# Issuing the stores of staged K and Q tiles from GpSimd instead of SyncE in a hybrid encoder layer

### What is the reference?

```python
p = x @ w_in                     # columns: q | k | v | u | gate_b | gate_c, 512 each
attn = mixed_dilated_attention(q, k, v)          # 8 heads of 64; (window, dilation) =
                                                 # (128,1), (512,4), (2048,16), ALiBi,
                                                 # combined by softmax(lse)
conv = gate_b * conv3_centred(gate_c * u)        # depthwise, width 3
mix = concat(rms(attn) * g_attn, rms(conv) * g_conv) @ w_o
x = LN1(alpha * x + mix)
x = LN2(alpha * x + (silu(x @ w_gate) * (x @ w_up)) @ w_down)   # D = 1024, DFF = 2816
```

### Which lines change?

In the first phase the branch for "st" (the store of one K or Q staging tile) moves from SyncE's walk of the list to GpSimd's. The waits, the addresses and the semaphores are the same; the branches for V's stores ("stv", "stvm") and V's loads ("vl") stay with SyncE.

```diff
@@ GpSimd's walk of P1.tl
                 elif t[0] == "wguc":
                     e.dma_start(out=wgu[t[1]]..., in_=w_gu_d[t[1]]...).then_inc(s_wguc[t[1] % 4], 16)
+                elif t[0] == "st":
+                    p = t[1]
+                    kind, c, n, j, i, b = prods[p]
+                    s, use = P1.st_slot[p]
+                    w.wait_ge(*ev_sem(p))
+                    g0 = c * 4096 + (n - 2) * 512
+                    if kind == "k":
+                        dst = ks[j, :, HALO + g0:HALO + g0 + 512]
+                    else:
+                        dst = qs[j, :, g0:g0 + 512]
+                    e.dma_start(out=dst, in_=st[s]).then_inc(s_st[s], 16)
                 elif t[0] == "conv":
@@ SyncE's walk of P1.tl
                 if t[0] == "p2":
                     tokens(t[1])
-                elif t[0] == "st":
-                    ... (the same ten lines)
                 elif t[0] == "stv":
```

### Where does the old version spend its time?

How to read it: one execution, slowest core, us unless ns; L and a number is a source line. 1 busy time by engine, 2 the same in 40 slices (tenths; PEclk the granted TensorE clock), 3 DMA queues, 4 the chain that set the end, 5 groups by cost and what they waited for, 6 DMA issues and landing times.

```text
span 3195.6 us, 53682 instructions; the slowest of 8 cores (3174.8 to 3195.6 us)
## 1 busy us (share of the span) xinstructions
PE 3086.9 (97%) x18688; PEld 1504.9 (47%) x18688; DVE 1541.7 (48%) x2301; ACT 966.1 (30%) x1277; POOL 1150.7 (36%) x791
## 2 busy tenths in 40 slices
PE   7999999999898879999999999999999999999998
PEld 3445555555455534444444444444444444444443
DVE  2236667676677844344444443343434443434333
ACT  1126677777676611111111111111111111111110
POOL 1302232233255634343442443434424334244230
PEclk9999999999999989999999999999999999999999
DMA  9798787777787763543544435435344354343531
GB/s 191 132 217 193 168 188 175 193 198 191 175 209 186 187 180 99 182 140 109 173 124 145 146 96 182 144 113 165 116 161 138 104 173 145 114 164 108 175 110 68
DMA packets 364181, 493.28 MB, mean 154 GB/s; under 512 B 174224, under 2 KB 288912, under 8 KB 361488
## 3 DMA queue, kind: packets, MB, share of 16 engines
q1 hardware_dynamic: 228224, 355.81, 35.8%
q0 software_dynamic: 53088, 81.33, 13.6%
q10 hardware_dynamic: 82608, 52.71, 6.8%
HBM read 433.19 MB, written 99.61 MB: 167 GB/s over the span
## 4 chain that ended last, share of the span: by engine, by line
PE 89%; DMA 4%; ACT 2%; DVE 2%; issue 2%; SPq 1%; POOL 0%; ACTq 0%; DVEq 0%; POOLq 0%; another core or an unknown queue 0%
PE ps L887 38%; PE ps L899 19%; PE ps L931 13%; PE ps L860 7%; PE ps L989 5%; PE ps L927 3%; PE ps L959 3%; DMA a_Vt<-vs 2%; DMA a_win<-w_in 1%; ACT a_PT L1100 1%; ACT a_acc L1108 1%; DVE a_acc L1353 0%; SPq L1577 0%; PE ps L847 0%; DMA a_st<-w_o 0%
## 5 line engine op out<-in xcount | busy, mean ns | idle before, releaser
L931 PE MATMUL ps<-a_xT,a_win 128*128 128x512 bf16 x2624 | 609.0, 382 | 29.0 <-ACT a_xT L1037 15.5
L887 PE MATMUL ps<-c_x1T,a_win 128*128 128x512 bf16 (+1 forms) x2816 | 620.4, 377 | 0.0
L887 PE MATMUL ps<-c_x1T,c_wr 128*128 128x512 bf16 (+1 forms) x2784 | 613.8, 377 | 0.0
L1031 ACT ACTIVATE c_sg<-ps 128x512 f32<-128x512 f32 x352 | 210.0, 597 | 1251.8 <-PE ps L887 1251.4
L1225 DVE TENSOR_TENSOR c_hTlo<-ps,c_sg 128x512 bf16<-128x512 f32 x320 | 221.1, 691 | 738.1 <-PE ps L887 726.1
L1100 ACT ACTIVATE a_PT<-ps 128x1024 bf16<-128x1024 f32 x384 | 387.3, 1023 | 134.2 <-PE ps L959 118.9
L887 PEld LDWEIGHTS ps<-c_x1T,a_win 128*128 128x128 bf16 x2816 | 273.6, 98 | 326.8
L887 PEld LDWEIGHTS ps<-c_x1T,c_wr 128*128 128x128 bf16 x2784 | 270.6, 98 | 323.0
L931 PEld LDWEIGHTS ps<-a_xT,a_win 128*128 128x128 bf16 x2624 | 251.8, 98 | 314.0 <-issue 45.8
L1343 DVE TENSOR_TENSOR a_PT<-a_PT,a_et 128x1024 bf16<-128x1024 bf16 x384 | 315.4, 835 | 163.8 <-ACT a_PT L1100 160.9
L1427 POOL TENSOR_TENSOR c_sc<-c_sc,mhalf 128x1 f32<-128x1 f32 x128 | 78.9, 616 | 831.5 <-DVE c_sc L1142 830.9
(11 more groups left out here) (123 smaller groups left out, 2870.4 us busy)
## 6 DMA issues: line engine op xcount, KB each, us to landing
a_win<-wgu SPq DMA_DIRECT2D x176, 512.0 KB, 3.6
c_wr<-wgu SPq DMA_DIRECT2D x174, 512.0 KB, 3.7
a_Vt<-vs SPq DMA_DIRECT2D x256, 192.0 KB, 4.1
yo<-c_ob POOLq DMA_DIRECT2D x63, 512.0 KB, 3.8
a_xT<-xt POOLq DMA_DIRECT2D x23, 1026.0 KB, 14.7
a_Kp<-ks ACTq DMA_DIRECT2D x16, 1024.0 KB, 10.1
a_Vt<-vs SPq DMA_DIRECT2D x64, 240.0 KB, 7.1
vs<-a_vst SPq DMA_DIRECT2D x72, 192.0 KB, 8.9
```

Of the source, the lines that this page charges most:

```text
L887: mm = e.matmul(pp[u][:, g, cols], lhsT=wr[wr_slot(gi)][:, g, k, :], rhs=x1T[:, k, cols], start=k == 0, stop=k == 7, skip_group_check=True)
L931: mm = e.matmul(bank(b)[:, 0:4 if i < 0 else 512], lhsT=win[:, cb, k, j * 128:(j + 1) * 128], rhs=rhs, start=k == 0, stop=k == 7, skip_gro ...
L1031: e.activation(out=sg[f % 2][:], in_=pp[u][:, 0, :], func=AF.Silu).then_inc(s_sg, 1)
```

### What were the times without the change?

| | before |
|---|---|
| median of 3 runs | 3201.75 us |
| the profiled execution, its own time | 3197.16 us |
| its span on the slowest core | 3195.6 us |
| TensorE busy | 3086.9 us (97%) |
| VectorE / ScalarE / GpSimd busy | 48% / 30% / 36% |
| TensorE idle until a V tile lands | 16.0 us in all, 7 times |
| loads of x tiles, issue to landing, min/median/max | 10.7 / 14.7 / 59.4 us |

### Faster or slower?

The edit hardly moved the run time (+0.39%).

| | before | after |
|---|---|---|
| median, us | 3200.79 (8 runs) | 3212.05 (8 runs) |
| ratio after/before | | 1.0039, 95% interval 1.0028 to 1.0050 |
| span of the slowest core in the profile, us | 3195.6 | 3203.3 |
| TensorE busy, us | 3086.9 | 3086.1 |

The kernel became slower by 0.39%, about 12 us. TensorE's busy time did not change, so the time went into waiting.

A forecast was written before the change was run, and what follows sets the result against it. The prediction took TensorE, busy 3086.9 of 3195.6 us, as the bound. Its terms, 3201.75 + 25 - 5 + 0, gave about 3221 us; it predicted 3220 us, range 3196 to 3246.

The forecast's parts named there:

- the 25 us of that stop: At the start, TensorE stops at about 54.9 us for a PSUM bank and restarts near 80 us: 25 us lost once.
- The 80 us: At the start, the first K stores land near 80 us, behind an x tile landing at about 78.5 us.
- the sum: Whole kernel: 3201.75 + 25 - 5 + 0 = about 3221 us.
- The 5 us back from a lighter SyncE: TensorE's waits for V tiles, 16.0 us before, shrink as SyncE brings them forward: perhaps 5 us back.
- The allowance of 0 to 10 us for x tiles ahead of stores: Later projected tiles: GpSimd queues about one x tile (14.7 us) per tile ahead of stores, costing 0 to 10 us.
- The rival: Attention part: stores queue behind x and weight casts, 80 us beside the 25, about 3305 us; slower by over 2%: 0.04.

### Why was the prediction nearly right, and what was too large in it?

**The cause was as predicted.** The main cause of the measured slowdown is one stop of TensorE at about 54 us: the first six K stores stand in GpSimd's queue behind five weight loads, an edge tile and two x tiles, so that none of the six staging tiles comes free, VectorE cannot copy the third product of the second K tile out of its PSUM bank (it waits 31.5 us), and the V product that needs this bank cannot begin. The prediction had TensorE stop within the second V tile's products, in the third of four, once, and with nothing to hide it. It stopped there on all eight cores, for 18.5 us in the mean. With the first 16 K and Q stores back on SyncE the stop was gone and the kernel took 0.9982 of the time before (interval 0.9951 to 1.0014); with only the first six on GpSimd it took 1.0060 (1.0045 to 1.0074). With only the first 16 there it took 1.0073 (1.0054 to 1.0091), about 23 us more, which is more than the one stop explains and stays open. With all stores left on GpSimd but its loads issued around them, it took 1.0011 (0.9980 to 1.0042), with no stop on a staging tile.

**The term that was mis-sized is the 25 us of that stop.** It was worked out as 80 minus 54.9 us. TensorE stopped at 53.6 us, close, but restarted at 72.2 us. The 80 us came from the x tile ahead of the stores, which landed 59.4 us after its issue before the change. That time was not a constant. After the change the x tile landed 49.9 us after its issue at 20.93 us, at 70.8 us, and the first store freed its tile at 71.3 us. The traces fit a lighter competition: between 20 and 71 us SyncE's queue moved 2.73 MB before and 0.79 MB after, since the moved stores stood behind the x tile instead of beside it, and since TensorE's stop held back V and Q stores as well; GpSimd's queue moved 6.44 and 7.94 MB. No run parts these two reasons. TensorE also waited about 3.4 us less for weights and x tiles (5.3 to 1.8 us, means of eight cores), a gain that the sum did not have, against about 2 us lost to a lower clock behind the stop, which it did not have either. Together 16.4 us were lost by the first attention matmul.

**The 5 us back from a lighter SyncE were near in size, but not from V tiles alone, and not settled in the total.** The prediction held the waits for V tiles, 16.0 us on the slowest core, to be the one thing that could come forward. On the slowest core of each profile they did fall by 5.1 us, to 10.9 us, but in the mean of the eight cores only by about 2 us (8.0 to 6.0 us). Between 230 and 300 us, where the attention starts, all of TensorE's waits fall by 3.6 us from before to after (7.8 to 4.2 us), and half of this is a wait on a staging tile (1.8 us) that the sum did not have. Beside a kernel with only the first six stores moved, on the same chip, they fall by 5.5 us (9.3 to 3.8), the kernel's median by 3.6 us and the mean span of the cores by 4.0 us (roughly 0 to 8).

**Nothing at the later tiles, as the sum had it.** The allowance of 0 to 10 us for x tiles ahead of stores was not needed: TensorE's waits on staging tiles are 1.8 us both before and after from 300 to 700 us, and 0.7 and 0.8 us from 700 to 1160 us (means of eight cores). The rival, 5 us lost at each of 16 tiles and 3305 us in all, would have needed just these waits.

**The sum** gave about 3221 us (its terms add up to 3221.75), 20 us above before; the median over all runs is 3212.05 us, 11 us above the 3200.79 us of before. Against that, the error is mostly in the stop, 6.5 us too long, and in the 3.4 us of earlier loads. In the later comparison, beside the kernel with six stores moved, the changed kernel took 1.0055 of the time before, about 18 us more (16 us in the mean span of the cores), so the total was 2 to 9 us too high, by the comparison taken.

### What carries over to other kernels?

When an issue of a DMA is moved to another engine, look first at what that engine has already queued when the moved one is issued, and at how many buffers can be written before the first one must come back: here six small stores behind some 7 MB of loads cost 18.5 us, while 120 later ones cost nothing that could be measured. A landing time read from the profile before holds the competition of that profile's other transfers, and the change alters these; here 59.4 us became 49.9 us. If the engine must have both kinds, issue only the loads that are needed first, then the small stores, then the rest: here the stop went away with every store left on GpSimd (1.0011 of the time before).

### What did the runs show of the hardware that was not expected?

A queue's backlog is not shared between engines though the DMA engines are: in the first 110 us of the kernels before and after, at DMA shares above 1 from 40 to 72 us on the slowest cores, K stores landed in 12.1 us (median) from SyncE and in 39.0 us from GpSimd. The Trainium skill, "DMA: Bandwidth & Descriptors", section "Issuing engines are not separate DMA queues", says that starting DMAs on several engines only saves the sequencers' time for starting them. That agrees with the bandwidth here: from 54 to 72 us the mean of the cores is 184 GB/s with the stores on SyncE, and 184 GB/s with them on GpSimd between its loads (167 GB/s in the changed kernel, while TensorE stood). It does not agree with the latency of one small store, which here went with what stood before it in its own queue (39.0 us behind all the loads, 14.4 us between them).

After a stop of 18.5 us TensorE was not at once at full speed. The granted clock was 1.00 (2.4 GHz) up to the stop, 0.60 over it and 0.77 in the 6 us behind it (means of stretches that hold both levels, 1.2 and 2.4 GHz), and 16 matmuls took 4.90 us on one core and up to 6.38 us on another, against 3.61 us just before the stop.

In the profile of the changed kernel four cores (1, 3, 4 and 7) wait 10.6 to 13.6 us for V tiles and the other four at most 0.7 us, one of each neighbouring pair; the first four have the longest spans (3200.2 to 3203.3 us, against 3185.9 to 3187.5 us). In the profile of the kernel before it is also one of each pair (0, 2, 4 and 7, with 10.7 to 16.0 us, against at most 5.5 us). Since the slowest core is the metric, waits for V tiles on these cores reach it. Why they fall on one of each pair was not tried.
